# Paged sample attention: four key batches loaded during the prompt's last heads, own slots for the values, norm turns placed between value products

## The diff under test

The buffer of the rounded input weights (w_hi) now belongs to the layer and is also the home of four key batches, two pages each. The key pages of samples 0 and 1 are issued once head 6's projection is done, those of samples 2 and 3 once head 7's is. In the block that follows, the values of samples 0 to 3 have slots of their own; keys and then values of samples 4 to 7 go into the key slots, each once the score that read the slot is done; the broadcast queries are loaded and waited for apart from the keys. TensorE turns the scores ahead of the eighth output group instead of behind it. The four norm turns, which stood ahead of the value products, are placed before the first and after the second, fourth and sixth of them, and VectorE's norm work is spread likewise. The two sample output groups are added to x together, with four additions of 8 x 1024 in place of eight of 8 x 512. The stores of x come behind the small transfer of own probabilities.

```diff
-        w_hi = m.sb("w_hi_a", [P, 2, KT, 4, A_DIM], F32R)
+        w_hi = c.w_hi
...
+            sp.dma_start(c.pages[:], io.page_table).then_inc(c.pages_in, 16)
...
+                sp.wait_ge(c.pages_in, 16)
+                for b in (2 * (h % 2), 2 * (h % 2) + 1):
+                    load_pages(sp, c, io.cache_k, c.k_pages[:, b], b, c.k_in[b])
                 store_kv(h, h % 2)
...
+def load_pages(sp, c, cache, dst, b, sem):
+
+    for g in range(NPG):
+        page = sp.value_load(c.pages[0:1, NPG * b + g:NPG * b + g + 1], min_val=0, max_val=cache.shape[0] - 1)
+        sp.dma_start(dst[:, g, :], cache[ds(page, 1), :, :].rearrange("a p n -> (a p) n")).then_inc(sem, 16)
...
-        vc = m.sb("kv_cache", [P, 4, NPG, D_MODEL])
-        kc = vc[:, 2:4]
+        kc = c.k_pages
+        vc = m.sb("v_pages", [P, 4, NPG, D_MODEL])
         qb = m.sb("q_bcast", [P, 2, D_MODEL])
         score = m.sb("score", [P, NPG, DEC, A_HEADS])
-        own_prod = m.sb("own_prod", [DEC, D_MODEL])
+        own_prod = smp[:, 1, :]
...
+        def v_of(b):
+            return vc[:, b] if b < 4 else kc[:, b - 4]
...
+            def load_q(b):
+                sp.dma_start(qb[:, b % 2, :], io.q_rows[b, :].partition_broadcast(P)).then_inc(q_in[b % 2], 16)
 
             def load_k(b):
-                if b >= 2:
-                    sp.wait_ge(score_done, b - 1)
-                load(io.cache_k, kc, b % 2, b, k_in[b % 2])
-                sp.dma_start(qb[:, b % 2, :], io.q_rows[b, :].partition_broadcast(P)).then_inc(k_in[b % 2], 16)
+                load_pages(sp, c, io.cache_k, kc[:, b % 4], b, k_in[b % 4])
 
             def load_v(b):
-                if b in (2, 3):
-                    sp.wait_ge(score_done, DEC - 3 + b)
-                elif b >= 4:
-                    sp.wait_ge(v_used, b - 3)
-                load(io.cache_v, vc, b % 4, b, v_in[b % 4])
-
-            load_k(0)
-            load_k(1)
+                load_pages(sp, c, io.cache_v, v_of(b), b, v_in[b % 4])
+
+            load_q(0)
+            load_q(1)
             load_v(0)
             load_v(1)
-            for b in range(2, DEC):
-                load_k(b)
-            load_v(2)
-            load_v(3)
-            for t in range(NT):
-                sp.wait_ge(taken, 2 * (t + 1))
-                sp.dma_start(io.x1_p[t * P:(t + 1) * P, :], x[:, t, :]).then_inc(x1_stored, 16)
+            for b in range(DEC):
+                sp.wait_ge(score_done, b + 1)
+                if b < 4:
+                    load_k(b + 4)
+                else:
+                    load_v(b)
+                if b + 2 < DEC:
+                    load_q(b + 2)
+                if b in (2, 3):
+                    load_v(b)
 
             sp.wait_ge(p_normed, 2)
             sp.dma_start(io.own_cells, own_p[:]).then_inc(own_pk, 16)
             sp.wait_ge(own_pk, 16)
             sp.dma_start(own[:], io.own_cells.rearrange("(b h) a -> b (h a)", b=DEC)).then_inc(own_pb, 16)
-            for b in range(4, DEC):
-                load_v(b)
+            for t in range(NT):
+                sp.wait_ge(taken, 2 * (t + 1))
+                sp.dma_start(io.x1_p[t * P:(t + 1) * P, :], x[:, t, :]).then_inc(x1_stored, 16)
             for s in range(2):
...
-                dve.wait_ge(k_in[b % 2], 48 * (b // 2 + 1))
-                k = kc[:, b % 2]
+                dve.wait_ge(k_in[b % 4], 32 * (b // 4 + 1))
+                dve.wait_ge(q_in[b % 2], 16 * (b // 2 + 1))
+                k = kc[:, b % 4]
...
+            def take_sample():
+
+                dve.wait_ge(out_done, 2 * TT)
+                cols = x[0:DEC, NT, :].rearrange("p (n d) -> p n d", n=2)
+                for j in range(3):
+                    chain(nc.vector.tensor_tensor(cols, cols, out_ps[QUADS[j], :, :], ALU.add))
+                nc.vector.tensor_tensor(cols, cols, out_ps[QUADS[3], :, :], ALU.add).then_inc(taken, 2)
+
             for b in range(DEC):
                 score_of(b)
-                take(b)
-            nm.vector_scale(dve, 0)
-            nm.vector_scale(dve, 1)
-
+                if b < DEC - 1:
+                    take(b)
+                if b == 1:
+                    dve.wait_ge(smp_in, 16 * 4)
+                    chain(nc.vector.tensor_tensor(own_prod, smp[:, 0, :], smp[:, 1, :], ALU.mult))
+                    nc.vector.tensor_reduce(own[:], by_head(own_prod), AX_X, ALU.add).then_inc(own_kept, 1)
             dve.wait_ge(sc_turned, 1)
...
-            nm.vector_store(dve, 0)
+            nm.vector_scale(dve, 0)
...
-            nm.vector_scale(dve, 2)
-            nm.vector_store(dve, 1)
-            nm.vector_scale(dve, 3)
+            nm.vector_scale(dve, 1)
+            take(DEC - 1)
...
-            nm.vector_store(dve, 2)
-            nm.vector_store(dve, 3)
-            for b in range(2, DEC):
-                place(b)
+            for t in range(NT):
+                place(t + 2)
+                nm.vector_store(dve, t)
+                if t + 2 < NT:
+                    nm.vector_scale(dve, t + 2)
+            place(DEC - 2)
+            place(DEC - 1)
...
-            take(2 * NT)
-            take(2 * NT + 1)
+            take_sample()
...
-            for g in range(2 * NT):
+            for g in range(2 * NT - 1):
                 out_group(g)
             pe.wait_ge(score_done, DEC)
             for g in range(NPG):
                 last = nc.tensor.transpose(sp_ps[0:N_ROW, 0, g * P:(g + 1) * P],
                                            score[:, g].rearrange("p b h -> p (b h)"), c.ident[:])
             last.then_inc(sc_turned, 1)
-            nm.tensor_turn(pe, 0)
-            nm.tensor_turn(pe, 1)
+            out_group(2 * NT - 1)
+            pe.wait_ge(zeroed, 2)
+            for j in range(4):
+                nc.tensor.matmul(o_ps[QUADS[j], :], zero[:], wo[:, 0, 0:512], start=True, stop=True)
             pe.wait_ge(p_normed, 1)
             for g in range(NPG):
                 last = nc.tensor.transpose(sp_ps[:, 1, g * N_ROW:(g + 1) * N_ROW], prob[:, g * P:(g + 1) * P],
                                            c.ident[0:N_ROW, 0:N_ROW])
             last.then_inc(p_turned, 1)
-            nm.tensor_turn(pe, 2)
-            nm.tensor_turn(pe, 3)
-
-            pe.wait_ge(zeroed, 2)
-            for j in range(4):
-                nc.tensor.matmul(o_ps[QUADS[j], :], zero[:], wo[:, 0, 0:512], start=True, stop=True)
-            with pe.Fori(0, DEC // 4) as i:
-                for j in range(4):
-                    pe.wait_ge(v_in[j], 32 * i + 32)
-                    pe.wait_ge(at_ready, 4 * i + j + 1)
-                    for g in range(NPG):
-                        for h in range(A_HEADS):
-                            cols = o_ps[QUADS[h % 4], (h // 4) * A_DIM:(h // 4 + 1) * A_DIM]
-                            last = nc.tensor.matmul(cols, p_at[:, j % 2, g, h, :], vc[:, j, g, h * A_DIM:(h + 1) * A_DIM],
-                                                    start=False, stop=True, skip_group_check=True)
-                    last.then_inc(v_used, 1)
+
+            def values(b):
+                pe.wait_ge(v_in[b % 4], 32 * (b // 4 + 1))
+                pe.wait_ge(at_ready, b + 1)
+                for g in range(NPG):
+                    for h in range(A_HEADS):
+                        cols = o_ps[QUADS[h % 4], (h // 4) * A_DIM:(h // 4 + 1) * A_DIM]
+                        last = nc.tensor.matmul(cols, p_at[:, b % 2, g, h, :], v_of(b)[:, g, h * A_DIM:(h + 1) * A_DIM],
+                                                start=False, stop=True, skip_group_check=True)
+                last.then_inc(v_used, 1)
+
+            nm.tensor_turn(pe, 0)
+            for b in range(DEC):
+                values(b)
+                if b in (1, 3, 5):
+                    nm.tensor_turn(pe, b // 2 + 1)
...
+            c.w_hi = a.sb("w_hi_a", [P, 2, KT, 4, A_DIM], F32R)
+            c.k_pages = a.twin("k_pages", c.w_hi, [P, 4, NPG, D_MODEL], F32)
+            c.k_in = [a.sem(f"k_in{j}") for j in range(4)]
+            c.pages = a.sb("pages", [1, DEC * NPG], I32)
+            c.pages_in = a.sem("pages_in")
```

More of the change, by code:

```diff
@@ L716, in build_sample_attention_and_out @@
         gain = m.sb("m_gain", [P, KT])
-        pages = m.sb("pages", [1, DEC * NPG], I32)
-        vc = m.sb("kv_cache", [P, 4, NPG, D_MODEL])
-        kc = vc[:, 2:4]
+        kc = c.k_pages
+        vc = m.sb("v_pages", [P, 4, NPG, D_MODEL])
         qb = m.sb("q_bcast", [P, 2, D_MODEL])
         score = m.sb("score", [P, NPG, DEC, A_HEADS])
-        own_prod = m.sb("own_prod", [DEC, D_MODEL])
+        own_prod = smp[:, 1, :]
         own = m.sb("own", [DEC, A_HEADS])
@@ L730, in build_sample_attention_and_out @@
         p_at = m.sb("p_at", [P, 2, NPG, A_HEADS, DEC])
-        o_s = m.sb("o_s", [DEC, D_MODEL])
+        o_s = smp[:, 0, :]
         zero = m.sb("zero_b", [P, DEC])
@@ L738, in build_sample_attention_and_out @@
         o_ps = m.ps("os_ps", [P, 512])
```

(69 more changed lines are left out.)

## The program it belongs to

```python
def attention_layer(x, q_pos0, k_past, v_past, norm_g, w_in, q_g, k_g, w_out):
    h = rmsnorm(x, norm_g)
    q, k, v, g = jnp.split(h @ w_in, 4, axis=-1)
    q = rope(rmsnorm(q.reshape(B, T, A_HEADS, A_HEAD_DIM), q_g), pos)
    k = rope(rmsnorm(k.reshape(B, T, A_HEADS, A_HEAD_DIM), k_g), pos)
    ...
    k_all = k if k_past is None else jnp.concatenate([k_past.astype(k.dtype), k], axis=1)
    v_all = v if v_past is None else jnp.concatenate([v_past.astype(v.dtype), v], axis=1)
    o = moba_attention(q, k_all, v_all, q_pos0).reshape(B, T, A_WIDTH)
    return x + (o * jax.nn.silu(g)) @ w_out, k, v
...
k_past = cache_k[j, page_table].reshape(DEC_BATCH, n_pages * PAGE_SIZE, A_HEADS, A_HEAD_DIM)
v_past = cache_v[j, page_table].reshape(DEC_BATCH, n_pages * PAGE_SIZE, A_HEADS, A_HEAD_DIM)
ys, ksm, vsm = attention_layer(ys, PAST_LEN, k_past, v_past, *wa)
```

## Where the time went without the edit

| | before |
|---|---|
| TensorE busy in the span | 1090.0 us (91%) |
| VectorE busy | 585.5 us (49%) |
| ScalarE busy | 341.6 us (29%) |
| GpSimd busy | 172.6 us (14%) |
| mean granted TensorE clock | 0.961 |
| mean DMA rate | 161 GB/s |
| 270 to 300 us: TensorE busy, DMA share | 19.91 of 30 us, 0.25 |
| 300 to 360 us: TensorE busy, DMA share by 20 us | 15.49, 18.73, 20.00 us; 0.82, 0.81, 0.74 |
| 380 to 400 us: TensorE busy, DMA share | 9.76 of 20 us, 0.84 |

### Profiler output for the unedited kernel

One profiled execution on the slowest core, in us unless ns is written; L12 is line 12 of the kernel. 1 busy time (PEld: TensorE's weight loads), 2 busy tenths in 40 slices (PEclk: granted clock), 3 DMA queues, 4 the chain that ended last, 5 costly groups with the idle time before them and its releaser, 6 DMA issues. The chain is left out here.

```text
span 1193.5 us, 14731 instructions
## 1 busy us (share of the span) xinstructions
PE 1090.0 (91%) x4981; PEld 712.8 (60%) x4981; DVE 585.5 (49%) x996; ACT 341.6 (29%) x641; POOL 172.6 (14%) x148
## 2 busy tenths in 40 slices
PE   5899999996896599999599999999999999996998
PEld 3677777773343287777464477446844585443776
DVE  4655555556476345454333643463444544456332
ACT  4433444423000011111244314431333223422310
POOL 5433444311000000000210102010110101010000
PEclk9999999997898699999799999999999999997999
DMA  8232222322875444444338952698249931984211
GB/s 239 71 90 79 69 67 70 89 89 89 305 250 204 165 78 144 143 142 180 75 116 302 358 142 91 221 338 226 90 134 333 306 82 40 317 322 151 71 71 72
DMA packets 140524, 191.57 MB, mean 161 GB/s; under 512 B 28482, under 2 KB 81586, under 8 KB 138902
## 3 DMA queue, kind: packets, MB, share of 16 engines
q1 hardware_dynamic: 112790, 156.25, 40.3%
q0 software_dynamic: 5808, 24.35, 6.3%
q10 hardware_dynamic: 21872, 10.28, 3.1%
HBM read 135.73 MB, written 55.24 MB: 160 GB/s over the span
## 5 line engine op out<-in xcount | busy, mean ns | idle before, releaser
L1800 DVE SCALAR_TENSOR_TENSOR state<-state,s_all,outer 128x1024 f32<-128x1024 f32 x64 | 81.3, 1283 | 104.0 <-DMA state<-in_state_C 76.0
L1989 PE MATMUL tok_ps<-w_og,hT 128*128 128x512 f32 (+1 forms) x320 | 121.5, 598 | 0.0
L1312 PE MATMUL xm_ps<-hT,shared 128*128 128x260 f32 x512 | 118.3, 390 | 1.5 <-PEq L111 1.2
L625 PE MATMUL pj<-w_hi_a,h_hi_a 128*128 128x512 f32 x256 | 106.5, 416 | 5.8 <-POOL w_lo_a L450 5.8
L1312 PEld LDWEIGHTS xm_ps<-hT,shared 128*128 128x128 f32 x512 | 97.5, 193 | 22.3 <-issue 5.5
L1660 ACT ACTIVATE outer<-v_bcast,k_cols 128x512 f32<-128x512 f32 x128 | 81.8, 710 | 86.7 <-DMA v_bcast<-keep_v_rows 86.7
L625 PE MATMUL pj<-w_lo_a,h_hi_a 128*128 128x512 f32 x256 | 101.2, 395 | 0.0
L625 PE MATMUL pj<-w_hi_a,h_lo 128*128 128x512 f32 x256 | 100.8, 394 | 0.0
L450 POOL TENSOR_TENSOR w_lo_a<-w_in,w_hi_a 128x1024 fp32r<-128x1024 f32 x32 | 77.9, 2458 | 88.8 <-ACT w_hi_a L325 49.6
L1989 PEld LDWEIGHTS tok_ps<-w_og,hT 128*128 128x128 f32 (+1 forms) x320 | 48.7, 169 | 70.1 <-issue 63.8
L1923 PE MATMUL col_ps<-hT,shared 128*128 128x260 f32 x384 | 86.7, 384 | 0.0
(11 more groups left out here) (273 smaller groups left out, 1607.5 us busy)
## 6 DMA issues: line engine op xcount, KB each, us to landing
state<-in_state_C SPq DMA_DIRECT2D x64, 512.0 KB, 5.6
out_C_sample<-state SPq DMA_DIRECT2D x64, 512.0 KB, 6.2
w_in<-in_a_w_in SPq DMA_DIRECT2D x64, 256.0 KB, 4.0
shared<-in_m_w_in SPq DMA_DIRECT2D x10, 1024.0 KB, 6.2
kv_cache<-in_cache_k SPq DMA_DIRECT2D x16, 512.0 KB, 4.7
kv_cache<-in_cache_v SPq DMA_DIRECT2D x16, 512.0 KB, 5.4
w_og<-in_m_w_in POOLq DMA_DIRECT2D x4, 2048.0 KB, 11.8
v_bcast<-keep_v_rows SPq DMA_DIRECT2D x32, 256.0 KB, 5.9
```

What stands on the lines that cost most here:

```text
L625: last = nc.tensor.matmul(pj[:, t % 2, :], a, b[:, j, k, :, :].rearrange("p m d -> p (m d)"), start=(k == 0 and n == 0), stop=(k == KT - 1 ...
L1312: last = nc.tensor.matmul(xm_ps[:, 2 * (f % 2) + s, 0:HALF], w[:, f // 2, k, (f % 2) * P:(f % 2 + 1) * P], c.hT[:, k, s * HALF:(s + 1) * H ...
L1800: nc.vector.scalar_tensor_tensor(out=state[:, k % 4], in0=state[:, k % 4], scalar=s_all[:, 0, ds(h, 1), b], in1=outer[:, g], op0=ALU.mult, ...
L1989: last = nc.tensor.matmul(tok_ps[out, u % 2, :], c.hT[:, k, t * P:t * P + p], wg[:, k, :], start=(k < sums), stop=(k >= KT - sums))
```

## Forecast, written ahead of the run

One chain was taken to bound the block: TensorE's output groups, last score, softmax, value products, samples' tail. A gain of 10.5 us up to the products' result less 2 in the tail gave 1191.8 us, range 1186 to 1196.5.

## Timing with the edit

The kernel needs nearly the same time, 0.29% less.

The kernel after the change took 1196.22 us, median of 20 runs, against 1200.05 us for the kernel before, also 20 runs: ratio 0.9971 with a 95% interval of 0.9958 to 0.9985, that is by the ratio 3.5 us less (1.8 to 5.0). One of the 20 runs of the kernel before took 1420.51 us; the ratio is one of fast runs and leaves it out. The forecast was 8.5 us less. The profiled execution of the kernel before was a quick one (1195.23 us against its median of 1200.05), so the two spans, 1193.5 and 1194.0 us, don't show the gain.

A forecast was written before the change was run, and what follows sets the result against it.

The forecast's parts named there:

- With keys resident that wait should go: TensorE's 3.8 us idle behind the first two output groups, ahead of VectorE's first addition, was to vanish with keys resident.
- the scores keep pace with TensorE: Output groups and scores: seven groups end near 353 us, scores turned at about 359 instead of 365.0 us.
- The order itself costs TensorE a wait for an addition and a score: Ahead of the scores' turn: the eighth score stands behind the seventh addition, so TensorE waits 0.7 + 2 x 2.3 us.
- The eighth group: TensorE's last output group, behind the scores' turn: about 8 us, ending near 367 us, with the softmax hidden beneath it.
- The value products end about 28.5 us behind the turn: Value products begin near 370 and end near 387 to 388 us, no longer delayed by late pages; about 10.5 us gained.
- The tail gives back 2 us: Samples' tail: four double-width additions, at most 5.6 us in place of 2.8, start after both sample groups; 2 us lost.
- The sum: Whole kernel: 10.5 us gained less 2 us in the tail, 8.5 us off 1200.3, giving 1191.8 us.
- The strongest way to the other side: Last two heads: 4 MB key reads delay output weights or stores, products wait on VectorE; near 1205 us; slower: 0.04.

## Looking back

### Why the gain was less than half of the forecast

**The main cause.** Positions are counted from TensorE's first output product in the block. The loads that the change left in the block were issued in an order that held up the scores: 2 MB of value pages (and 1 MB of keys behind them) beside the 2 MB of the residual x, and the broadcast queries of samples 2 to 7 each behind a megabyte of key or value pages. Loading four samples' keys early removed the wait for keys, and the scores were still turned 64.6 us into the block, against 63.0 before. With only the order of issue changed, pages behind x and each query ahead of the pages of its turn, the same kernel turned its scores at 56.7 us and took 1189.3 us against 1201.51 for the kernel before, a ratio of 0.9894 (0.9872 to 0.9915). Whether the new order alone would also speed up the kernel before was not run. In the profile all that the change gained came from behind the turn, where the values of samples 4 to 7 were already there and the norm turns lay between the products.

**Step by step.**

- *"With keys resident that wait should go", the 3.8 us TensorE stood behind its second group.* This is the step that failed. The wait did not go, it became 5.62 us. The addition it waits for needs x as well as its turn on VectorE, and x, issued at 306.51 us beside two queries and four value pages, had not landed before 323.25 us. Before the change VectorE could not have added earlier either, since its first score waited for a query until 316.0 us and took until 320.6; x was there by then, and no trace shows for how long. The prediction counted keys and never asked when x lands.
- *Behind that the scores keep pace with TensorE, and the turn comes at about 57 us of the block (359 in the profile of before).* Wrong too: it came at 64.6, 7.6 later. Besides x, the queries of samples 4 to 7 were late by 3.67, 1.24, 1.17 and 0.70 us. With the value pages behind x alone the turn stayed at 64.8, because that edit also held back sample 2's query, whose score then waited 5.86 us; with each query issued ahead of the pages and x left as it was, it came at 62.6; with both at 56.7. The forecast 57 is what the kernel reached with both orders changed.
- *The order itself costs TensorE a wait for an addition and a score, 5.3 us.* Right: in the kernel with the queries issued ahead of the pages, where no score but the first waited for its query, TensorE stood 5.30 us ahead of the turn. The eighth group, put at 8 us, took 9.7 after the change and 8.2 to 9.6 in the other kernels. After the change it began at the lower of the two clock levels, 1.2 GHz: after TensorE had stood for 8.96 us the mean granted clock was 0.50 from 368 to 372 us and 0.65 from 372 to 376.
- *The value products end about 28.5 us behind the turn (387.5 less 359).* VectorE took up their result 25.8 us behind it, 2.7 better. The products ran in 0.96 us a sample at the full clock, where 1.5 had been assumed, and the waits for VectorE's placing were 0.41, 0.34 and 1.23 us, 2.0 in all, as assumed. The pages of samples 4 to 7 were issued from 46.6 us of the block on, not from 40, and no product waited for one. With the values of samples 4 to 7 loaded late again this stretch took 31.6 us and the gain was gone (ratio 1.001, 0.9994 to 1.0026); with the norm turns put back ahead of the products it took 28.3. So both parts of the change count here, the early pages more.
- *The tail gives back 2 us, as four additions take at most 5.6 us in place of 2.8.* The difference of these two is 2.8, of which the sum took 2 without saying why. The four additions of 8 x 1024 took 5.0 us, 2.2 more than the 2.8 before. They began 0.1 us after the last product and not 0.4, and TensorE's part ran 1.25 us faster: the turn of the gated rows took 0.66 us instead of 1.02 and the sample groups 5.23 instead of 6.12, at a mean granted clock of 0.72 (398 to 404 us) against 0.55 before the change (402 to 408 us). So only 0.6 us was given back.
- *The sum.* 8.5 forecast, less 7.6 at the turn, plus 2.7 for the products, plus 1.4 in the tail, is 5.0, and the block is 4.9 us shorter. The measured 3.5 (1.8 to 5.0) is lower by 1.4, and its interval holds the 4.9. No experiment was made on that rest, and single profiles can't settle it: behind the block the execution took 776.7 us before and 779.7 after the change, and 775.5 to 783.0 in the other kernels, whose second layer is the same. The better products and tail (4.1 us) made up for part of the turn; without them the miss would have been larger.
- *The strongest way to the other side: the early key reads hold up the heads.* They didn't. From the first head's key store to the last one's it took 222.0 us before and 222.1 after, and with no key page read under the heads 222.2. The other half of that rival, that the products wait on VectorE each time, came to the 2.0 us above.

**How the queues account for it.** In this kernel transfers in flight together slowed each other: x took 16.7 us from issue to use beside the value pages (306.51 to 323.25) and 11.1 with the pages held back (306.75 to 317.83). The Trainium skill ("DMA: Bandwidth & Descriptors", sections "Issuing engines are not separate DMA queues" and "Queues, rings and completion order") says that transfers started by different engines run on the same 16 DMA engines and interleave, and that on each of these engines the descriptors of one ring are consumed in order. The traces agree: x comes from ScalarE's queue and was slowed by pages from SyncE's; in SyncE's queue a query issued behind 1 MB of pages was waited for up to 3.67 us, and issued ahead of them (x left as it was) not at all but for the first.

### What to carry to other kernels

Moving one operand of a chain ahead pays only up to the operand that lands next: list for each step everything it waits for (here keys, query and x), with the landing of each, and order the issues by first use. An operand that is read soon goes ahead of large prefetches in a queue, and a prefetch that isn't read for 75 us (here the first value pages, issued at 306 and read at 381 us) stays out of the way of what is read in 10 or 20. A late operand can hide what a later one costs, so removing one alone can measure little (2.0 us here for the queries, 7.9 with x as well); try them together before you drop either. And look at what a wait holds back behind it: the one that kept the value pages behind x also delayed the issue of a query by 9.7 us, and that took back what the early x had gained.

### What the runs showed that was not expected

- Two edits that only change when transfers are issued, worth 0 (its wait also held back a query) and 2.0 us at the turn by themselves, brought 7.9 us together.
- Loading 4 MB less inside the block was worth little: with those keys loaded in the block again the result came 1.1 us later and the block was 2.2 us longer.
- Late pages cost more than their own wait: behind waits of 2.07 and 1.92 us the same products took 1.90 and 3.60 us instead of 1.06 and 1.93, at a granted clock of 0.50 from 390 to 399 us.
